# Encoder trunk on one core: the opening's modulation quarters on VectorE, a second early expert half, x in two tiles

## The chip, the core and the metric

The kernel runs on one core of a Trainium2 chip. The metric is the device time of one execution in microseconds (us). The core has a TensorE (PE) for matmuls, its weight loads shown apart as PEld; a VectorE (DVE); a ScalarE (ACT); a GpSimd (POOL); a SyncE (SP), which here issues nearly all loads; and 16 DMA engines that move data between HBM and the on-chip memory. The engines run their own programs and meet only at semaphores. A "slot" below is one fifth of a ring buffer of 5 x 2 MB that holds weights.

## The reference

Two layers on 256 tokens of 1024 channels, all in f32. What matters here is the modulation, which scales and shifts the normed input of each half layer, and the experts.

```python
for l in range(DEPTH):                                   # DEPTH = 2
    mod = jax.nn.silu(c) @ w_ada[l] + b_ada[l]           # (1, 6*1024)
    sh1, sc1, gt1, sh2, sc2, gt2 = jnp.split(mod[:, None, :], 6, axis=-1)
    h = rmsnorm(x, g_mix[l]) * (1 + sc1) + sh1
    x = x + gt1 * mixer(h, ...)                          # conv and latent attention, gated
    h = rmsnorm(x, g_ffn[l]) * (1 + sc2) + sh2
    x = x + gt2 * moe(h, ...)                            # 16 experts, top 2 of one group, and a shared one

def moe(h, ...):
    ...
    a = jax.nn.silu(jnp.einsum('bsd,edf->bsef', h, w_e_gate)) * jnp.einsum('bsd,edf->bsef', h, w_e_up)
    a = a * combine.astype(h.dtype)[..., None]
    routed = jnp.einsum('bsef,efd->bsd', a, w_e_down)
    shared = (jax.nn.silu(h @ w_s_gate) * (h @ w_s_up)) @ w_s_down
    return routed + shared
```

## The kernel before, in words

**The opening (layer 0).** The first product of the layer needs h, and h needs the shift and scale of the modulation. They are made in four quarters of 256 channels. Chunk `("ada", 0, i)` is a 2 MB slot with the columns of quarter i: 256 of the shift and 256 of the scale, one DMA each. `first_products(i)` multiplies them on TensorE with c (its silu, `c_act`): 8 matmuls of 512 columns. ACT copies the row that results out of the accumulator (`first_row_copy`), `first_columns(i)` turns it into columns by 4 tiny matmuls, DVE adds the bias and makes the gain (`first_modulation`), and ACT and DVE each modulate one 128-channel block of the quarter (`first_block`). Then TensorE multiplies the two blocks with the slot `("first", i)` of w_in: `first_unit(i, 0..3)` and `first_latents(i)`. In round i, between unit 1 and unit 2, TensorE also does `first_products(i + 1)`, and behind unit 2 `first_columns(i + 1)`.

**The order of loads.** SP walks through a list of chunks, each of one slot. Chunk n waits until chunk n - 5 has been read (its `freed_by` semaphore), then its DMAs are issued. Ahead of the list SP waits for c, then loads x in one DMA. ACT issues the small loads, among them `load_bias(1)` and `load_bias(2)`, 8 DMAs of 64 KB, right after the squares of x.

**The experts (each layer).** Tokens are gathered per expert into 7 passes (of 2, 2, 4, 2, 1, 1, 4 experts). The gather is done in three groups of columns: passes 0 and 1, passes 2 to 4, passes 5 and 6 (`gather_rest(1)` and `gather_rest(2)` are the second and third), in 8 blocks n each, whose results ACT (even n) and DVE (odd n) modulate into `hE`. For each pass there are `gate_up(i)`, `turn_act(i)`, `down(i)` and `add_tokens(i)`. `turn_weighted` turns the weighted one-hot matrix; ACT reads it (`read_turned`), DVE makes `combT` of it, and then gates the shared expert's down weights (`sdown_sb`). TensorE's program before is `gate_up(0)`, `gather_rest(1)`, `turn_weighted`, `gate_up(1)`, `gather_rest(2)`, `turn_act(0)`, `down(0)`, `gate_up(2)`, and so on. The weights come in the chunks shared, gate/up of pass 0 (second half), gate/up of pass 1 (two), down 0, gate/up of pass 2 (four), down 1, and so on; the first half of pass 0 lies in `early`, a space outside the ring. From pass 2 on the experts are chosen by load, and SP waits for that choice (`order_ready`).

## Time and profile before

| | us |
|---|---|
| median of 3 runs (737.6 to 741.21) | 738.78 |
| the profiled execution | 737.78 |
| its span, first to last instruction | 736.0 |
| TensorE busy | 680.1 (92%) |
| VectorE busy | 366.8 (50%) |
| ScalarE busy | 155.2 (21%) |
| DMA, mean over the span | 290 GB/s |

The span counts from the first instruction; all times in rows are from there. A row of the timeline gives the start, how long the group takes, the engine, the line, the operation, what it writes and reads, how many instructions it merges, and in brackets the idle time ahead of it and what ended it. An f32 matmul stands as two passes, so 8 matmuls are "x16"; a transpose ("turn") is one. The granted clock is 1.00 at the upper of TensorE's two levels (2.4 GHz) and falls towards 0.5 at the lower (1.2 GHz).

### The profile page before, as it was taken

To read this page: it belongs to the slowest core of one execution; us is meant where nothing else is said; L and a number is where in the kernel's file an instruction comes from. 1 tells how busy PE (TensorE), PEld (TensorE's weight loads), DVE (VectorE), ACT (ScalarE), POOL (GpSimd) and SP (SyncE) were. 2 spreads that over 40 slices of the span, in tenths; PEclk is the share of its full clock that TensorE was granted. 3 is DMA by queue.
4 is the path that set the end of the run, shared out by engine and by line. 5 is a ranking of instruction groups with operands and counts; after the bars stand their busy time and mean duration, and the time that the engine had idled before them with its cause. 6 is when DMAs were issued, how large, how long until landed. Compare 5 with 4: busy or idle time off the path is not lost.

```text
span 736.0 us, 8985 instructions
## 1 busy us (share of the span) xinstructions
PE 680.1 (92%) x3322; PEld 455.6 (62%) x3322; DVE 366.8 (50%) x735; ACT 155.2 (21%) x371; POOL 38.4 (5%) x35
## 2 busy tenths in 40 slices
PE   1999998999999999989879999899999999998985
PEld 0677787888746864434336878788875686443432
DVE  2211355768668874255262031867664387525525
ACT  1202241322102242111131112223210224201111
POOL 1000030002011000000000001200200000000000
PEclk9999999999999999999999999999999999999999
DMA  8999332689798977999999253367899437799994
GB/s 262 370 345 401 147 122 106 229 342 356 293 399 329 385 281 263 405 402 394 390 366 389 98 201 115 115 228 285 348 349 407 153 116 226 240 405 401 394 389 174
DMA packets 81607, 213.81 MB, mean 290 GB/s; under 512 B 7374, under 2 KB 16660, under 8 KB 76440
## 3 DMA queue, kind: packets, MB, share of 16 engines
q1 hardware_dynamic: 78432, 211.57, 76.9%
q10 hardware_dynamic: 3128, 1.63, 0.9%
q8 instruction: 28, 0.46, 0.3%
q14 instruction: 19, 0.16, 0.1%
HBM read 212.13 MB, written 1.05 MB: 290 GB/s over the span
## 4 chain that ended last, share of the span: by engine, by line
PE 69%; DMA 10%; DVE 8%; SPq 7%; issue 2%; ACT 2%; POOL 1%; DVEq 0%; ACTq 0%; POOLq 0%
PE psum L1817 25%; PE psum L2232 9%; SPq L630 6%; DMA ring<-in_w_e_up 4%; DMA ring<-in_w_ada 4%; PE psum L1893 4%; PE psum L2083 4%; PE psum L2147 4%; PE psum L1767 4%; PE psum L2096 3%; PE psum L2261 3%; PE psum L2042 2%; PE psum L1938 2%; DVE work L1363 2%; PE psum L2274 2%
## 5 line engine op out<-in xcount | busy, mean ns | idle before, releaser
L1817 PE MATMUL psum<-hT,ring 128*128 128x256 f32 x768 | 170.4, 380 | 0.0
L1817 PEld LDWEIGHTS psum<-hT,ring 128*128 128x128 f32 x768 | 146.3, 191 | 20.8 <-issue 0.8
L2232 PE MATMUL psum<-ring,work 128*32 128x512 f32 (+2 forms) x480 | 96.2, 614 | 11.9 <-DMA ring<-in_w_e_up 11.8
L2232 PEld LDWEIGHTS psum<-ring,work 128*32 128x32 f32 (+2 forms) x480 | 31.5, 132 | 73.4 <-issue 65.1
L1817 PE MATMUL psum<-work,ring 128*128 128x256 f32 x256 | 56.2, 380 | 1.9 <-DVE work L1347 1.1
L2083 PE MATMUL psum<-ring,work 128*128 128x512 f32 (+1 forms) x160 | 56.2, 508 | 1.4 <-DMA ring<-in_w_o 1.4
L1767 PE MATMUL psum<-ident,work 128*128 128x128 f32 (+3 forms) x266 | 40.5, 283 | 15.4 <-DVE work L1335 3.6
L1817 PEld LDWEIGHTS psum<-work,ring 128*128 128x128 f32 x256 | 48.4, 190 | 10.1 <-DVE work L1347 2.0
L2261 PE MATMUL psum<-ring,work 128*32 128x512 f32 (+2 forms) x256 | 51.3, 597 | 2.1 <-ACT work L1043 1.1
L1767 PEld LDWEIGHTS psum<-ident,work 128*128 128x128 f32 (+3 forms) x266 | 30.5, 141 | 35.2 <-issue 16.5
L1363 DVE SCALAR_TENSOR_TENSOR work<-ring,c_act,work 128x2048 f32<-128x2048 f32 x21 | 49.6, 2361 | 2.3 <-DMA ring<-in_w_ada 2.0
L2083 PEld LDWEIGHTS psum<-ring,work 128*128 128x128 f32 x160 | 29.9, 190 | 26.5 <-issue 22.8
L1694 DVE SCALAR_TENSOR_TENSOR w_lat<-psum,slot_weight,gate_rows 128x512 f32<-128x512 f32 x28 | 21.0, 748 | 49.6 <-PE psum L2261 49.6
L704 POOL TENSOR_TENSOR rstd<-mean_sq,minus_half 128x1 f32<-128x1 f32 (+2 forms) x14 | 23.0, 1645 | 367.5 <-DVE mean_sq L1142 195.9
L1025 ACT ACTIVATE y_high<-w_lat 128x512 fp32r<-128x512 f32 x28 | 17.7, 631 | 90.6 <-DVE w_lat L1700 90.6
L1663 DVE SCALAR_TENSOR_TENSOR work<-work,psum 128x256 f32<-128x256 f32 x14 | 5.9, 420 | 60.7 <-ACT work L1030 60.7
L2261 PEld LDWEIGHTS psum<-ring,work 128*32 128x32 f32 (+2 forms) x256 | 16.3, 129 | 29.3 <-issue 25.7
L1363 DVE SCALAR_TENSOR_TENSOR w_lat<-ring,c_act,w_lat 128x2048 f32<-128x2048 f32 x14 | 33.1, 2368 | 0.2
L1893 PE MATMUL psum<-hT,ring 128*128 128x256 f32 x128 | 29.9, 384 | 0.5 <-ACT hT L836 0.5
L2096 PE MATMUL psum<-hT,ring 128*128 128x128 f32 (+1 forms) x192 | 30.1, 313 | 0.0
L2096 PEld LDWEIGHTS psum<-hT,ring 128*128 128x128 f32 x192 | 26.6, 191 | 3.4 <-issue 1.7
L1893 PEld LDWEIGHTS psum<-hT,ring 128*128 128x128 f32 x128 | 23.8, 190 | 7.0 <-issue 3.5
(246 smaller groups left out, 751.6 us busy)
## 6 DMA issues: line engine op xcount, KB each, us to landing
ring<-in_w_ada SPq DMA_DIRECT2D x20, 2048.0 KB, 9.2
ring<-in_w_in SPq DMA_DIRECT2D x12, 2048.0 KB, 10.9
ring<-in_w_e_down SPq DMA_DIRECT2D x16, 1024.0 KB, 12.9
ring<-in_w_e_gate SPq DMA_DIRECT2D x64, 256.0 KB, 6.5
ring<-in_w_e_up SPq DMA_DIRECT2D x64, 256.0 KB, 7.2
ring<-in_w_e_down SPq DMA_DIRECT2D x32, 512.0 KB, 11.7
ring<-in_w_e_gate SPq DMA_DIRECT2D x28, 512.0 KB, 9.6
ring<-in_w_e_up SPq DMA_DIRECT2D x28, 512.0 KB, 10.7
```

The source lines that it names most:

```text
L630: sp.dma_start(dst, src).then_inc(signalled.sem, 16)
L704: gp.tensor_tensor(rstd[:, at], mean_sq[:, at], minus_half[:, at], ALU.pow) \
L1363: ins = nc.vector.scalar_tensor_tensor(out=acc, in0=w[:, k, :], scalar=c_act[:, q, 0:1], in1=acc, op0=ALU.mult, op1=ALU.add)
L1694: nc.vector.scalar_tensor_tensor(out=y[:, at], in0=psum[:, 7 - half, :], scalar=slot_weight[:, i - 1:i], in1=gate_rows[:, 1, at], op0=ALU. ...
L1767: return nc.tensor.transpose(dst, src, ident[0:src.shape[0], 0:src.shape[0]])
L1817: ins = nc.tensor.matmul(psum[:, b, m * S:(m + 1) * S], w[:, q, a + m * P:a + (m + 1) * P], src[:, q, :], start=q == 0, stop=q == k - 1)
L1893: ins = nc.tensor.matmul(psum[:, FIRST_BANK[n], m * S:(m + 1) * S], w[:, k, a + m * P:a + (m + 1) * P], hT[:, q, :], start=q == 0 and m == ...
L2083: ins = nc.tensor.matmul(psum[:, bank, 0:width], merged[:, q, t * P:(t + 1) * P], w[:, q, at:at + width], start=q == 0, stop=q == C - 1)
L2096: ins = nc.tensor.matmul(psum[:, bank, a + at.start:a + at.stop], w_shared[:, m // FC * C + q, m % FC * P:(m % FC + 1) * P], hT[:, q, at], ...
L2147: ins = nc.tensor.matmul(psum[:, bank, 0:at.stop - at.start], part_x[:, t, q * P:(q + 1) * P], onehot[:, t, at], start=start and t == 0, s ...
L2232: ins = nc.tensor.matmul(psum[k * width:(k + 1) * width, 4 + i % 2, :] .rearrange("p (g n) -> p g n", g=2), hE[:, q, i * P + k * width:i * ...
L2261: ins = nc.tensor.matmul(psum[k * width:(k + 1) * width, 7 - half, :], aT[:, q, k * width:(k + 1) * width], w[:, k * FC + q, :], start=q = ...
```

## The change

It has three parts.

1. **The opening.** Only quarter 0 still goes through `first_products`. For quarters 1 to 3 DVE multiplies the eight 128-row blocks of the slot by c and sums them (`scale_first`): 8 operations of 256 columns for the shift half and 8 for the scale half, each linked to the one before. `first_columns` then sums over the partitions by a matmul with ones. The scale half of each quarter has a semaphore of its own. TensorE's program begins with 20 turns of the identity whose result nobody reads (`keep_busy`), and the turning of x and of the parameters stands ahead of `first_products`. SP does not wait for c; x comes in two DMAs, one per tile of 128 tokens, and is squared and normed tile by tile. `load_bias(1)` and `load_bias(2)` move behind the last `first_block` of ACT.
2. **The second early half.** The second half of pass 0's gate/up weights goes into `early[1]`, outside the ring, loaded ahead of the shared expert's chunk (`EARLY_TOO_BEFORE`) once `merged_ready(l, 4)` is there. Its chunk leaves the list. Buffers move to make room (xn, x_squared, x_masked, hE in three groups).
3. **The order of the experts' beginning.** TensorE does `gate_up(1)` right behind `gate_up(0)`, then `turn_act(0)`, two blocks of `gather_rest(1)`, `down(0)`, the other six blocks, `turn_weighted`, `gather_rest(2)`, `gate_up(2)`. ACT and DVE follow: their work on the second and third group, the turned matrix and `sdown_sb` stand in step 1.

The diff, cut to its core:

```diff
-    TURN_BANKS = (5, 6, 7, 6)
+    TURN_BANKS = (4, 5, 4, 5)
...
-        early = part(5128, CHUNK)
+        early = (part(5128, CHUNK), part(12296, CHUNK))
...
-            for part_no in range(1 if i == 0 else 0, n):
+            for part_no in range(n if i else 0):
...
+            chunk(("ada", 0, i), [(C, 0, 0, shift), (C, 0, 2 * P, scale, first_scale_loaded[i])],
+                  first_sums(0, 2 * i) if i else ada_products_done(0))
...
-            sp.wait_ge(c_loaded.sem, 16)
...
+                    if n == number[EARLY_TOO_BEFORE(l)]:
+                        sp.wait_ge(*merged_ready(l, 4))
+                        load(early[1], gate_up_pieces(l, 0, 1), early_loaded[1])
...
+            def scale_first(i):
+                w = slot(("ada", 0, i), C)
+                for k in range(2):
+                    at = slice(k * 2 * P, (k + 1) * 2 * P)
+                    acc = first_acc[:, i, at]
+                    if k == 0:
+                        ve.wait_ge(*loaded(("ada", 0, i)))
+                    else:
+                        ve.wait_ge(first_scale_loaded[i].sem, 16)
+                    link(nc.vector.tensor_scalar(acc, w[:, 0, at], c_act[:, 0, 0:1], None, ALU.mult))
+                    for q in range(1, C):
+                        ins = nc.vector.scalar_tensor_tensor(out=acc, in0=w[:, q, at], scalar=c_act[:, q, 0:1],
+                                                             in1=acc, op0=ALU.mult, op1=ALU.add)
...
-            first_modulation(1)
-            first_block(1)
-            angles()
-            for i in range(2, 4):
+            for i in range(1, 4):
+                scale_first(i)
                 first_modulation(i)
                 first_block(i)
+                if i == 1:
+                    angles()
...
+                pe.wait_ge(*(first_sums(0, 2 * i) if i else first_row(0)))
                 for b in range(4):
+                    ins = nc.tensor.matmul(psum[:, 7, 4 * i + b:4 * i + b + 1],
+                                           (first_acc[:, i] if i else ada_row)[:, b * P:(b + 1) * P],
+                                           ones_f[:, 0:1] if i else pick[:, :], start=True, stop=True)
...
-            first_products(0)
+            keep_busy(20, 7)
+            turn_x(0, 0, [0])
             pe.wait_ge(params_loaded.sem, 16 * 6)
...
-            turn_x(0, 0, [0])
+            turn_x(0, 0, [1])
+            first_products()
             pe.wait_ge(*pick_ready(0))
             first_columns(0)
-            turn_x(0, 0, [1])
...
-                if i < 3:
-                    first_products(i + 1)
...
-                    if i == 0:
-                        gather_rest(1)
-                        turn_weighted()
-                    elif i == 1:
-                        gather_rest(2)
-                        pe.wait_ge(*weights_read(l, 4))
                     if 1 <= i <= STEPS:
                         turn_act(i - 1)
+                    if i == 1:
+                        gather_rest(1, range(2))
...
                     if 1 <= i <= STEPS:
                         down(i - 1)
+                    if i == 1:
+                        gather_rest(1, range(2, C))
+                        turn_weighted()
+                        gather_rest(2)
+                        pe.wait_ge(*weights_read(l, 4))
```

How the order moves on the engines is shown at three places. A row names the line, the operation, the buffers and the shape.

TensorE at the start of the program, before: c is turned, then the eight products of quarter 0 (ring, c_act), the parameters, x, the columns.

```order
L1767 MATMUL psum<-ident,work 128x8
L1856 MATMUL psum<-ring,c_act 32x512 x8
L1767 MATMUL psum<-ident,work 128x62
L1767 MATMUL psum<-ident,work 128x4 x4
L1767 MATMUL psum<-ident,work 128x128 x8
L1864 MATMUL psum<-pick,ada_row 128x1 x4
```

TensorE at the same place now:

```order
L1791 MATMUL psum<-ident,work 128x8
L1791 MATMUL psum<-ident 128x128 x20
L1791 MATMUL psum<-ident,work 128x128 x8
L1791 MATMUL psum<-ident,work 128x62
L1791 MATMUL psum<-ident,work 128x4 x4
L1791 MATMUL psum<-ident,work 128x128 x8
L1884 MATMUL psum<-ring,c_act 32x512 x8
L1893 MATMUL psum<-pick,ada_row 128x1 x4
```

All turns now stand ahead of the products, with 20 turns of the identity ahead of them, and no products of quarters 1 to 3 follow anywhere.

TensorE in the expert stage of layer 0, before: the end of gate/up of pass 0 (L2232), the gather (L2147, one pair of rows per block and part of x), the turned one-hot, gate/up of pass 1, and later down 0 (L2261).

```order
L2232 MATMUL psum<-work 64x512 x8
L2232 MATMUL psum<-ring,work 64x512 x8
L2147 MATMUL psum<-onehot,x_low 128x384 x2
...
L1767 MATMUL psum<-ident,work 128x128 x14
L2232 MATMUL psum<-ring,work 64x512 x16
L2147 MATMUL psum<-onehot,x_low 128x256 x2
...
L1767 MATMUL psum<-ident,work 128x128 x2
L2261 MATMUL psum<-ring,work 64x512 x8
L2232 MATMUL psum<-ring,work 32x512 x32
```

TensorE at the same place now:

```order
L2263 MATMUL psum<-work 64x512 x16
L2263 MATMUL psum<-ring,work 64x512 x16
L1791 MATMUL psum<-ident,work 128x128 x2
L2176 MATMUL psum<-onehot,x_low 128x384 x2
...
L2292 MATMUL psum<-ring,work 64x512 x8
L2176 MATMUL psum<-onehot,x_low 128x384 x2
...
L1791 MATMUL psum<-ident,work 128x128 x14
L2176 MATMUL psum<-onehot,x_low 128x256 x2
...
L2263 MATMUL psum<-ring,work 32x512 x32
```

Gate/up of pass 1 and down 0 moved ahead of nearly the whole gather, so three ring slots are read earlier.

VectorE at the same stage, before: the activation of pass 0 (L1663, L1665), the odd blocks of the second group (L1563), combT (L1675), the next gain, sdown_sb (L1681), the activation of pass 1, the odd blocks of the third group, y of pass 0 (L1694).

```order
L1663 SCALAR_TENSOR_TENSOR work<-work,psum 128x256
L1665 SCALAR_TENSOR_TENSOR work<-work,psum 128x256
L1563 TENSOR_SCALAR work<-psum,gain,mod_cols 128x384 x4
L1675 TENSOR_SCALAR combT<-w_lat 128x512 x3
L1675 TENSOR_SCALAR combT<-w_lat 128x256
L1179 SCALAR_TENSOR_TENSOR gain<-mod_cols,cols 128x8
L1681 TENSOR_TENSOR sdown_sb<-sdown_sb,gate_rows 128x2048
L1663 SCALAR_TENSOR_TENSOR work<-work,psum 128x256
L1665 SCALAR_TENSOR_TENSOR work<-work,psum 128x256
L1563 TENSOR_SCALAR work<-psum,gain,mod_cols 128x256 x4
L1694 SCALAR_TENSOR_TENSOR w_lat<-psum,slot_weight,gate_rows 128x512
```

VectorE at the same place now:

```order
L1688 SCALAR_TENSOR_TENSOR work<-work,psum 128x256
L1586 TENSOR_SCALAR work<-psum,gain,mod_cols 128x384 x4
L1697 TENSOR_SCALAR combT<-w_lat 128x512 x3
L1697 TENSOR_SCALAR combT<-w_lat 128x256
L1185 SCALAR_TENSOR_TENSOR gain<-mod_cols,cols 128x8
L1703 TENSOR_TENSOR sdown_sb<-sdown_sb,gate_rows 128x2048
L1586 TENSOR_SCALAR work<-psum,gain,mod_cols 128x256 x4
L1718 SCALAR_TENSOR_TENSOR w_lat<-psum,slot_weight,gate_rows 128x512
```

Both activations (the first row here ends them) now stand ahead of the gathered blocks, and sdown_sb stands right between combT and the odd blocks of the third group.

## Rows read from the trace of the kernel before

**Rows 1.** The timeline of the first 24 us: start, us, engine, line, operation.

```profile
2.31 0.45 SPq L645 DMA_DIRECT2D x_sb<-in_x  x1
...
6.48 0.29 DVE L1105 TENSOR_SCALAR c_act<-c_tmp 128x256 f32<-128x256 f32 x1
...
15.99 3.64 PE L1856 MATMUL psum<-ring,c_act 128*32 128x512 f32 x16 [12.78 <-DMA ring<-in_w_ada]
...
19.56 1.94 PE L1767 MATMUL psum<-ident,work 62*128 62x62 f32 x13
19.68 0.60 ACT L828 ACTIVATE ada_row<-psum 128x512 f32<-128x512 f32 x1 [10.14 <-PE psum L1856]
...
21.34 0.95 PE L1864 MATMUL psum<-pick,ada_row 128*128 128x1 f32 x8
...
23.73 3.72 PE L1893 MATMUL psum<-hT,ring 128*128 128x256 f32 x16 [0.51 <-ACT hT L836]
```

**Rows 2.** Loads issued in the first 60 us: engine, count, KB each, median us to landing.

```profile
ada_bias<-in_b_ada ACTq DMA_DIRECT2D x8, 64.0 KB, 6.9
```

**Rows 3.** The timeline of the quarters 1 to 3 and the end of the opening.

```profile
30.18 1.92 PE L1856 MATMUL psum<-ring,c_act 128*32 128x512 f32 x16
...
35.57 0.16 DVE L1113 CAST pos_f<-pos_i 128x2 f32<-128x2 int32 x1
...
36.48 2.96 PE L1878 MATMUL psum<-ring,hT 128*128 128x416 f32 x8
...
38.33 0.20 DVE L1133 TENSOR_SCALAR work<-work 128x64 f32<-128x64 f32 x1
...
71.47 3.83 PE L1817 MATMUL psum<-hT,ring 128*128 128x256 f32 x17
```

**Rows 4.** Two linked VectorE operations of 256 columns, and the one on sdown_sb.

```profile
267.26 0.42 DVE L1663 SCALAR_TENSOR_TENSOR work<-work,psum 128x256 f32<-128x256 f32 x1 [0.85 <-ACT work L1030]
267.71 0.42 DVE L1665 SCALAR_TENSOR_TENSOR work<-work,psum 128x256 f32<-128x256 f32 x1
...
276.12 2.29 DVE L1681 TENSOR_TENSOR sdown_sb<-sdown_sb,gate_rows 128x2048 f32<-128x2048 f32 x1
```

**Rows 5.** By stretch: busy us of PE, PEld, DVE, ACT, POOL; clock; DMA share; GB/s.

```profile
30.00:40.00 10.00, 10.00 (x53) 6.62 (x53) 3.27 (x17) 2.74 (x4) 0.00 (x0) 1.00 1.05 362
...
220.00:230.00 10.00, 10.00 (x30) 5.33 (x29) 8.92 (x10) 0.72 (x2) 2.56 (x1) 1.00 0.73 263
...
270.00:280.00 10.00, 9.21 (x53) 5.55 (x53) 5.72 (x9) 4.01 (x16) 0.00 (x0) 1.00 0.46 154
...
290.00:300.00 10.00, 10.00 (x76) 3.29 (x73) 3.52 (x7) 1.99 (x4) 0.00 (x0) 1.00 1.02 396
```

**Rows 6.** TensorE's timeline in the experts of layer 0.

```profile
263.19 3.60 PE L2232 MATMUL psum<-ring,work 128*64 128x512 f32 x16
...
275.01 7.09 PE L2232 MATMUL psum<-ring,work 128*64 128x512 f32 x32
...
290.49 7.07 PE L2232 MATMUL psum<-ring,work 128*32 128x512 f32 x64
...
326.72 8.80 PE L2232 MATMUL psum<-ring,work 128*128 128x512 f32 x16 [3.26 <-DMA ring<-in_w_e_up]
...
361.07 3.60 PE L2232 MATMUL psum<-ring,work 128*32 128x512 f32 x16 [2.02 <-DMA ring<-in_w_e_up]
```

**Rows 7.** The same in layer 1.

```profile
676.89 7.10 PE L2232 MATMUL psum<-ring,work 128*128 128x512 f32 x16 [3.07 <-DMA ring<-in_w_e_up]
...
711.21 1.92 PE L2232 MATMUL psum<-ring,work 128*32 128x512 f32 x16 [3.44 <-DMA ring<-in_w_e_up]
```

**Rows 8.** Loads issued in 292.7 to 293.2 us, columns as in group 2.

```profile
ring<-in_w_e_gate SPq DMA_DIRECT2D x1, 512.0 KB, 7.7
```

**Rows 9.** Loads issued in 258 to 262 us.

```profile
ring<-in_w_e_gate SPq DMA_DIRECT2D x4, 256.0 KB, 3.8
```

**Rows 10.** Waits in 195 to 390 us: us in total, times, longest.

```profile
PEld psum L2096 <- DMA ring<-in_w_s_up: 0.2, 1, 0.2
```

More of the change, by code:

```diff
@@ L307, in trunk @@
         pool = signal("pool_step_done")
[L308 removed]
+        ada_products_done = signal("ada_products_done")
+        first_scale_loaded = [signal(f"first_scale{i}_loaded") for i in range(4)]
+        first_sums = signal("first_rows_scaled_and_summed", 6)
         ada_scaled = signal("ada_rows_scaled")
@@ L513, in trunk @@
             a = i * 2 * P
-            chunk(("ada", 0, i), [(C, 0, k * 2 * P, w_ada[0, :, k * D + a:k * D + a + 2 * P]
-                                   .rearrange("(c p) n -> p c n", p=P)) for k in range(2)],
-                  ada_products_done(0, i + 1))
+            shift, scale = (w_ada[0, :, k * D + a:k * D + a + 2 * P].rearrange("(c p) n -> p c n", p=P) for k in range(2))
+            chunk(("ada", 0, i), [(C, 0, 0, shift), (C, 0, 2 * P, scale, first_scale_loaded[i])],
+                  first_sums(0, 2 * i) if i else ada_products_done(0))
             chunk(("first", i), [(2, 0, 0, w_in[0, a:a + 2 * P, o_cc:o_cc + FIRST_COLS]
@@ L554, in trunk @@
         EARLY_BEFORE = lambda l: ("wo0", l)
+        EARLY_TOO_BEFORE = lambda l: ("shared", l)
         def slot(key, k):
@@ L579, in col, with gathered @@
             return cols[:, PRM[name, l] + i:PRM[name, l] + i + n]
+        def gathered(q, a, n):
+            g = [i for i in range(3) if GATHER[i][0] * P <= a < GATHER[i][1] * P][0]
+            a -= GATHER[g][0] * P
+            return hE_groups[g][:, q, a:a + n]
         def cols_of(g):
@@ L625, in load @@
             def load(slot_at, pieces, signalled):
-                for rows, a, at, src in pieces:
+                for rows, a, at, src, *own in pieces:
                     if callable(src):
@@ L649, in _ @@
                         sp.wait_ge(*qkT_psum(l, NH))
-                        load(early, gate_up_pieces(l, 0, 0), early_loaded)
+                        load(early[0], gate_up_pieces(l, 0, 0), early_loaded[0])
+                    if n == number[EARLY_TOO_BEFORE(l)]:
+                        sp.wait_ge(*merged_ready(l, 4))
+                        load(early[1], gate_up_pieces(l, 0, 1), early_loaded[1])
                 if n >= RING:
@@ L1044, in _ @@
                             .then_inc(aT_ready.sem, 1)
+                        if i == 1:
+                            for n in range(C, 2 * C, 2):
+                                modulate_gathered(n, n % 4)
+                            read_turned()
+                            for n in range(2 * C, 3 * C, 2):
+                                modulate_gathered(n, n % 4)
                         copy_high(i - 1)
@@ L1223, in _ @@
                 mean_square(mean_sq[:, t:t + 1], sumsq[:, t, 0:1], D).then_inc(ms_ready.sem, 1)
-            for t in range(T):
                 norm_tile(0, t + 1, t)
@@ L1562, in modulate_gathered @@
                     ve.wait_ge(*gather_psum(l, n + 1))
-                    nc.vector.tensor_scalar(hE[:, q, at], psum[:, bank, 0:at.stop - at.start], gain[:, l % 2, 1, q:q + 1],
+                    nc.vector.tensor_scalar(hE_groups[g][:, q, :], psum[:, bank, 0:at.stop - at.start], gain[:, l % 2, 1, q:q + 1],
                                             sh_of(l, 1)[:, q:q + 1], ALU.mult, ALU.add).then_inc(hE_dve.sem, 1)
@@ L1683, in _ @@
                             .then_inc(sdown_gated.sem, 1)
+                        for n in range(2 * C + 1, 3 * C, 2):
+                            modulate_gathered(n, n % 4)
                     if i >= 1:
@@ L1767, in turn, with keep_busy @@
                 return nc.tensor.transpose(dst, src, ident[0:src.shape[0], 0:src.shape[0]])
+            def keep_busy(n, bank):
+                for _ in range(n):
+                    turn(psum[:, bank, 0:P], ident[:, :])
             def ada_reduce(s, bank):
@@ L1845, in _, with first_products @@
             pe.wait_ge(*c_ready(0))
-            def first_products(i):
-                pe.wait_ge(*loaded(("ada", 0, i)))
-                w = slot(("ada", 0, i), C)
-                if i:
-                    pe.wait_ge(*first_row(0, i))
+            def first_products():
+                pe.wait_ge(*loaded(("ada", 0, 0)))
+                pe.wait_ge(first_scale_loaded[0].sem, 16)
+                w = slot(("ada", 0, 0), C)
                 for half in range(2):
@@ L2167, in _, with gather_rest @@
                     gather_part(n, FIRST_BANKS[n], x_high, False, True).then_inc(gather_psum.sem, 1)
-                def gather_rest(g):
+                def gather_rest(g, blocks=range(C)):
                     if g == 1:
                         pe.wait_ge(*onehot_ready(l, 2))
-                    for n in range(g * C, (g + 1) * C):
+                    for n in range(g * C + blocks.start, g * C + blocks.stop):
                         if n >= C + 4:
@@ L2219, in gate_up @@
                     for part_no in range(n):
-                        if i == 0 and part_no == 0:
-                            pe.wait_ge(*early_loaded(l, 16 * 4))
-                            w = early
+                        if i == 0:
+                            pe.wait_ge(*early_loaded[part_no](l, 16 * 4))
+                            w = early[part_no]
                         else:
```

97 lines of the change are left out of this document (44 added, 53 removed).

## The prediction

> **What bounds the kernel now.** I read the page first: TensorE is busy for 680 of 736 us, so a change counts only where TensorE stands still, does work that falls away, or runs at its lower clock. Then I read the chain of waits for the places where something else is on it, and the timeline at those places. There are two that this change touches.
>
> The opening. TensorE stands still for 12.8 us until the first quarter of the modulation has landed, at about 15.9 [rows 1]. From there to the first unit, at 23.73, lie 7.7 us: the products (3.64 us), 13 turns (1.94), the columns and the modulation, 2.4 us from the first column to the first unit [rows 1]. Then it is busy without a gap until the opening's end at 71.5; a round takes 36.48 - 23.73 = 12.75 us, with 1.92 us of products in it [rows 1, 3]. The load queue is full all that time, 362 GB/s [rows 5].
>
> The experts. In layer 0 TensorE waits for gate/up weights 3.26 and 2.02 us, and behind each wait runs for a while at half speed: the 16 passes at 326.72 take 8.80 us, where the same 16 take 7.10 in layer 1 [rows 6, 7]. In layer 1 the waits are 3.07 and 3.44 us [rows 7]. What is late is the load queue, and it was not full before: 154 GB/s in 270 to 280 us, while from 290 on it moves 396 [rows 5]. The slots were not free. So weights that could be loaded earlier would pay, and that is what parts 2 and 3 work on.
>
> **Part 1, the start.** SP no longer waits for c, so x is issued about 1.5 us sooner than 2.31 [rows 1]. Eight bias loads of 64 KB, 0.52 MB, leave the stretch ahead of the first quarter [rows 2]; at 362 GB/s [rows 5] they are 1.4 us, and I count 1.2. The first quarter lands at 15.9 - 2.7 = 13.2. TensorE starts its 20 idle turns at 6.8, when c_act is there [rows 1]. A turn costs 1.94/13 = 0.15 us [rows 1], twice that at the lower clock: 3 to 6 us, I take 4.4. With x's 16 turns and the parameters' 5 (3.0 us together at that price) it comes to 14.2, so here the turns are late by a us, not the load. Then the products: 1.9 us at the upper clock [rows 3], 3.6 at the lower [rows 1]. The engine has worked from 6.8 on, so I take 1.9. Copy of the row 0.6, then 2.4 from column to unit [rows 1], with 0.1 between: the first unit at 19.2, 4.5 us sooner. Bounds: 2.8 (lower clock), 5.4 (turns out of the way).
>
> **Part 1, the quarters.** Three times the products leave TensorE: with the steps between them 3 x 1.85 = 5.55 us [rows 3]. In their place each round may wait for VectorE. No row shows this operation on a slot; the nearest is the linked pair of 256 columns, 0.45 us from start to start [rows 4], so 16 cost 7.2 us and a half quarter 3.6. A quarter with its weights is 2 + 1.44 MB and lands every 10 us at 362 GB/s. Quarter 1: its shift half lands at about 20.7, its scale half at 23.6; sums at 24.4 and 28.0. TensorE reaches the columns at 19.2 + 8.4 = 27.6: a wait of 0.4. Quarter 2: VectorE is held by the block of quarter 1 until 30 and by the angles (3.0 us [rows 3]), now between quarters 1 and 2; 33.2 + 7.2 = 40.4 against 38.9 on TensorE: a wait of 1.5. Quarter 3: sums at 49.6, TensorE at 51.5, no wait. Sum: -5.55 + 1.9 = -3.6. Bounds: -5.5 without any wait, -1.5 if the quarters land no sooner than now (quarter 1 then costs 2.6 us of waiting and quarter 2 1.4). The opening gives 8.1 us in all; I call it 8.0. What follows up to 200 us is bound by TensorE and short chains on VectorE and moves along. The eight bias loads now sit on ScalarE behind the last block, some 4 us of issuing; the squares of the latents come up to 1.8 us later there, in the shadow of the four units that TensorE still has to do (7 us), so I count nothing; if ScalarE is held twice as long, 1 us.
>
> By the Trainium skill, "VectorE: DVE Perf Modes", the section on the TRN2 errata, a small operation from the on-chip memory pays a fixed price per instruction and tiles should have 512 elements or more, which speaks against 16 operations of 256. Its table would make one 314 cycles or 0.33 us (an estimate); the measured 0.42 us is longer. With the page's price both waits vanish and the sum is 1.9 us lower; the row decides.
>
> **Part 2 and 3.** Follow the slots of layer 0. Gate/up of pass 0 ends at 266.8 [rows 6]. Before, gate/up of pass 1 ran from 275.0 to 282.1 and down 0 ended at 290.5 [rows 6]; the fourth chunk of pass 2 and down 1 could be issued only behind them. Now pass 1 runs from 266.8 to 273.8 and down 0 is through at 279.1 (0.2 for the turn, 1.4 for two blocks, 3.7). One slot less is taken, since the second half of pass 0 lies outside the ring. So everything up to down 1 is issued by 280 and, at 396 GB/s, has landed by 289. Before, when the next load, gate/up of pass 3, was issued at 292.8, the queue was still busy: its first 512 KB took 7.7 us [rows 8], where pieces issued into a quiet queue take 3.8 [rows 9]: 3.9 us of queue.
>
> Against that, `gate_up(2)` starts a little later. Behind down 0 come six blocks (4.2), the turned one-hot with its waits for ScalarE (2.2) and the third group. Its sixth block waits for an odd block that VectorE modulates only after sdown_sb, 2.29 us [rows 4], which now stands in front: a wait of 1.9. I get 291.3 instead of 290.5, and gate/up of pass 3 issued at 293.2 instead of 292.8. The queue is full from there to the end of the stage, so the last weights, and the end, come 3.9 - 0.4 = 3.5 us sooner in each layer. In layer 0 the half speed behind 3.26 us of waiting (1.7 us) goes or stays hidden behind the next wait; I count nothing. Also there, early[1] stands ahead of the shared expert's weights, for which TensorE already waits 0.2 us [rows 10]. Its 2.1 MB take 5.3 us; the queue has room for them in 220 to 230, where it moves 263 GB/s [rows 5], 3.4 us short of full. So at most 1.9 us overhang, and I take 1.5. In layer 1 that stretch has no such load of the modulation behind it, and I take nothing. Layer 0: -3.5 + 1.5 = -2.0; layer 1: -3.5. Bounds for each: -1.0 (the queue's 3.9 us are mostly landing time of the larger piece) and -7.5 (the queue's lead grows, since it no longer stops in between, and all waits and slow passes go: 3.26 + 2.02 + 1.7 in layer 0, 3.07 + 3.44 in layer 1).
>
> The Trainium skill, "DMA: Bandwidth & Descriptors", the section on bandwidth, wants loads of 1 MB or more and gives 341 GB/s at that size, which speaks against 512 KB pieces for early[1] and x. Here pieces of 256 and 512 KB move at 396 GB/s [rows 5]. At the page's rate the overhang would be 0.9 us longer, and the sum so much less.
>
> **The sum.** -8.0 - 2.0 - 3.5 = -13.5 us on the profiled execution's 737.8, which gives 724.3. The median of the runs lies 1.0 above that execution, so I predict 725; the times below stand against the median too.
>
> **Rivals.**
> - The loads bound the opening: quarters land as now, the first round starts at the lower clock, and the experts gain 1 us each. -2.8 - 1.5 - 2 + 1.5 = -4.8, 734. For it speaks that the queue is full there [rows 5]. Against it: quarter 1, landing ten us behind the first at 26, is used at 30.2 [rows 3], so there is time in hand.
> - The experts' waits vanish: -8.0 - 7.0 + 1.5 - 6.5 = -20.0, 719; with a start at its best and no waits for VectorE it is 716. For it speaks that the queue had 60% of its room free in 270 to 280 [rows 5]. Against: once full, it stays full to the end.
> - Slower: VectorE's operations on a slot cost far more than 0.45 us, because the slots are being filled next door, and TensorE waits for each quarter. A round then lasts 16 p + 2.2 us. At p = 1.2 that is 21.4 us instead of 12.75, three times +8.65, less 4.5 at the start and 5.5 in the experts: +16, 755. It decides from p = 0.87 on. Against it: the linked pair at 0.45 us ran while the queue was moving data too.
> - The change doesn't keep TensorE awake: it stands still again before the products, and they run at the lower clock. That is the lower bound of the start, 727 in all.
> - Little is left: the opening gains 4 us, and the new wait for sdown_sb and the late `gate_up(2)` eat the experts' lead, 735.
>
> **How the numbers follow.** The forecast, from 721 to 730 with the sleeping engine in it, 0.55; the experts' waits vanish 0.2; loads bound the opening 0.12; little left 0.08; slower 0.05. From 715 to 734 most of the first three lie inside, and about two in ten are left out. 0.5% is 3.7 us, about what a measurement of this kernel can tell from no change. The first three are faster by more than that, 0.87; little left is the same, 0.08; slower 0.05.
>
> **What would show it.** The first unit at 19 to 20 us, and the products there in 1.9 us, not 3.6. Rounds of 11 to 12.5 us. The VectorE operations on slots at 0.42 to 0.45 us. The units of cb (the first group of line 1817 before) at 63 to 64 us instead of 71.5. The load rate in the 10 us behind `gate_up(0)` near 400 GB/s. Waits for gate/up weights still there in the last pass, but smaller. It is wrong if the rounds last over 13 us, if `gate_up(2)` starts more than 3 us later in its stage than computed, or if the waits for weights stay as they are.

## The result and the profile after

The median is 734.83 us (728.73 to 735.99, 8 runs) against 740.23 us of the kernel before beside it (737.6 to 742.56, 8 runs): a ratio of 0.991, 95% interval 0.9887 to 0.9933 (the two medians alone give 0.993). By the medians that is 5.4 us faster; forecast were 725 us, 13.5 us faster, and a range that ends at 734. The sign is right, the size is not, and the time lies outside the range. Among the runs below, one execution of sdown_late (736.06 us, at a clock of 0.970) counts as slow and is left out of its ratio.

| | before | after |
|---|---|---|
| profiled execution, us | 737.78 | 734.65 |
| its span, us | 736.0 | 732.9 |
| mean granted clock of TensorE | 0.989 | 0.977 |
| TensorE busy, us | 680.1 | 684.6 |

The third row is the one to stop at. TensorE has lost three times the products (5.8 us) and been given 20 idle turns (4.53 us), and it is busy for 4.5 us longer: the rest of its work takes some 5.8 us more than before. Below are rows from the timeline of the kernel after (columns as in [rows 1]), down to 66.82 the opening, then the first layer's heads and experts, and from 379.11 on the second layer.

```profile
6.85 4.53 PE L1791 MATMUL psum<-ident 128*128 128x128 f32 x20 [3.64 <-DVE c_act L1111]
...
11.17 3.71 PE L1791 MATMUL psum<-ident,work 128*128 128x128 f32 x21
...
14.81 1.93 PE L1884 MATMUL psum<-ring,c_act 128*32 128x512 f32 x16
17.54 1.02 PE L1893 MATMUL psum<-pick,ada_row 128*128 128x1 f32 x8 [0.81 <-ACT ada_row L849]
...
19.46 0.34 DVE L1226 TENSOR_SCALAR work<-ring,c_act 128x256 f32<-128x256 f32 x1
...
19.64 5.38 PE L1923 MATMUL psum<-hT,ring 128*128 128x256 f32 x16 [1.08 <-ACT hT L841]
...
19.83 3.61 DVE L1228 SCALAR_TENSOR_TENSOR work<-ring,c_act,work 128x256 f32<-128x256 f32 x7
...
42.11 1.05 PE L1893 MATMUL psum<-ones_f,work 128*128 128x1 f32 x8 [1.98 <-DVE work L1228]
43.02 3.13 PE L1923 MATMUL psum<-hT,ring 128*128 128x256 f32 x8
45.95 3.53 PE L1908 MATMUL psum<-ring,hT 128*128 128x416 f32 x8
...
66.82 3.40 PE L1846 MATMUL psum<-hT,ring 128*128 128x256 f32 x15
...
112.58 0.64 PE L1791 MATMUL psum<-ident,work 128*96 128x128 f32 x4 [1.82 <-DVE work L1358]
113.91 0.64 PE L1791 MATMUL psum<-ident,work 128*96 128x128 f32 x4 [0.69 <-ACT work L955]
...
232.40 2.05 PE L2125 MATMUL psum<-hT,ring 128*128 128x128 f32 x16 [2.76 <-DMA ring<-in_w_s_up]
...
286.05 0.50 PE L2176 MATMUL psum<-onehot,x_low 128*128 128x256 f32 x2 [1.57 <-DVE work L1586]
...
355.14 3.64 PE L2263 MATMUL psum<-ring,work 128*32 128x512 f32 x16 [3.87 <-DMA ring<-in_w_e_up]
...
379.11 3.67 PE L1791 MATMUL psum<-ident,work 128*128 128x128 f32 x16 [3.04 <-DVE work L1165]
...
473.51 8.89 PE L1846 MATMUL psum<-hT,ring 128*128 128x256 f32 x32
...
708.18 2.61 PE L2263 MATMUL psum<-ring,work 128*32 128x512 f32 x16 [3.44 <-DMA ring<-in_w_e_up]
```

Read the durations against the same work elsewhere. The first unit's 16 matmuls take 5.38 us where they took 3.72 [rows 1]; the 8 behind 42.11 take 3.13 where the same 8 take 1.97 at 30.18 and 55.31; the 32 at 473.51 take 8.89 us where 32 such take 7.07. The engine is busy, but slowly. By stretch, columns as in [rows 5], the granted clock says so:

```profile
20.00:25.00 5.00, 5.00 (x17) 4.10 (x16) 4.64 (x11) 0.00 (x0) 0.00 (x0) 0.68 1.04 401
44.00:49.00 5.00, 5.00 (x14) 3.16 (x13) 4.64 (x12) 0.26 (x1) 0.00 (x0) 0.69 1.05 390
...
220.00:230.00 10.00, 9.64 (x45) 7.46 (x43) 9.26 (x12) 3.91 (x12) 2.56 (x1) 1.00 1.02 408
250.00:255.00 5.00, 5.00 (x35) 4.61 (x34) 3.79 (x9) 3.07 (x5) 0.00 (x0) 1.00 0.03 12
290.00:300.00 10.00, 10.00 (x62) 3.73 (x51) 2.81 (x6) 1.47 (x4) 0.00 (x0) 1.00 0.88 320
...
355.00:360.00 5.00, 4.86 (x20) 1.75 (x21) 0.70 (x2) 0.77 (x2) 0.00 (x0) 0.50 1.04 389
379.00:384.00 5.00, 4.89 (x18) 4.11 (x19) 2.84 (x8) 1.93 (x4) 0.14 (x1) 0.50 0.98 341
471.00:476.00 5.00, 5.00 (x14) 4.14 (x15) 1.36 (x4) 1.61 (x5) 0.00 (x0) 0.50 0.00 0
710.00:715.00 5.00, 5.00 (x17) 3.09 (x14) 0.84 (x2) 0.77 (x2) 0.00 (x0) 0.73 1.05 386
```

Each stretch at the lower level stands behind a pause of TensorE: 0.81 and 1.08 us at 17 to 20, 1.98 at 42, 3.87 at 355, 3.04 at 379, 1.82 and 0.68 ahead of 471, 3.44 at 708. Not every pause has such a stretch behind it: in this same execution the 2.76 us at 232.40 have none (the 16 matmuls take 2.05 us), nor have the 1.82 and 0.69 us at 112 to 114, which are the first layer's pauses at the same place as those ahead of 471.

How far the kernel after is ahead of the one before, place by place:

| place | ahead, us | what happened since the place above |
|---|---|---|
| units of cb, 66.82 for 71.47 | 4.6 | |
| output projection, 200.52 for 206.66 | 6.1 | before had a lower stretch near 121, after none |
| `gate_up(0)`, 255.88 for 259.70 | 3.8 | 2.76 us of waiting for the shared weights |
| last weights of layer 0, 355.14 for 361.07 | 5.9 | the queue's lead, 2.1 |
| second layer's first latents, 382.77 for 386.60 | 3.8 | lower stretches at 355 and 379 |
| second unit behind the heads' first turning in layer 1, 483.97 for 484.52 | 0.6 | lower stretch at 471 |
| last weights of layer 1, 708.18 for 711.21 | 3.0 | the queue's lead, 2.5 |
| span | 3.1 | lower stretch at 710, against shorter last steps |

### The profile page after: what moved, and what is told of

It reads as the page before. It is cut to its first block, busy times and chain, and to the rows that moved or that the text cites. A ratio compares the mean times of both kernels' runs of the same rounds, so it can differ in the third digit from the quotient of the medians.

```text
span 732.9 us, 8973 instructions
## 1 busy us (share of the span) xinstructions
PE 684.6 (93%) x3294; PEld 464.3 (63%) x3294; DVE 388.7 (53%) x783; ACT 153.7 (21%) x368; POOL 38.2 (5%) x35
## 4 chain that ended last, share of the span: by engine, by line
PE 75%; DVE 10%; DMA 8%; ACT 2%; issue 2%; SPq 2%; ACTq 1%; DVEq 0%; POOL 0%; POOLq 0%
PE psum L1846 23%; PE psum L2263 11%; PE psum L2112 7%; PE psum L1791 5%; PE psum L2292 4%; DMA ring<-in_w_e_up 4%; PE psum L2125 4%; PE psum L1923 3%; PE psum L2176 3%; PE psum L2305 3%; DMA ring<-in_w_o 2%; PE psum L2217 2%; PE psum L2071 2%; SPq L639 2%; PE psum L1967 2%
## 5 line engine op out<-in xcount | busy, mean ns | idle before, releaser
L1846 PE MATMUL psum<-hT,ring 128*128 128x256 f32 x768 | 171.7, 382 | 0.0
L1846 PEld LDWEIGHTS psum<-hT,ring 128*128 128x128 f32 x768 | 147.2, 192 | 21.1 <-issue 0.8
L2263 PE MATMUL psum<-ring,work 128*32 128x512 f32 (+2 forms) x448 | 88.0, 618 | 7.7 <-DMA ring<-in_w_e_up 7.7
L2263 PEld LDWEIGHTS psum<-ring,work 128*32 128x32 f32 (+2 forms) x448 | 28.7, 131 | 63.0 <-issue 51.8
L1791 PE MATMUL psum<-ident,work 128*128 128x128 f32 (+3 forms) x266 | 43.2, 296 | 14.8 <-DVE work L1358 3.6
L1791 PEld LDWEIGHTS psum<-ident,work 128*128 128x128 f32 (+3 forms) x266 | 32.4, 148 | 35.7 <-issue 17.5
L2292 PE MATMUL psum<-ring,work 128*32 128x512 f32 (+2 forms) x256 | 50.9, 596 | 0.0
L2292 PEld LDWEIGHTS psum<-ring,work 128*32 128x32 f32 (+2 forms) x256 | 16.1, 129 | 27.0 <-issue 26.4
L1923 PE MATMUL psum<-hT,ring 128*128 128x256 f32 x128 | 32.1, 408 | 1.1 <-ACT hT L841 1.1
L2125 PEld LDWEIGHTS psum<-hT,ring 128*128 128x128 f32 x192 | 26.6, 191 | 6.3 <-DMA ring<-in_w_s_up 3.2
L1923 PEld LDWEIGHTS psum<-hT,ring 128*128 128x128 f32 x128 | 25.8, 204 | 6.1 <-issue 1.3
```

The lines of the kernel that those rows point to most:

```text
L1791: return nc.tensor.transpose(dst, src, ident[0:src.shape[0], 0:src.shape[0]])
L1846: ins = nc.tensor.matmul(psum[:, b, m * S:(m + 1) * S], w[:, q, a + m * P:a + (m + 1) * P], src[:, q, :], start=q == 0, stop=q == k - 1)
L1923: ins = nc.tensor.matmul(psum[:, FIRST_BANK[n], m * S:(m + 1) * S], w[:, k, a + m * P:a + (m + 1) * P], hT[:, q, :], start=q == 0 and m == ...
L2125: ins = nc.tensor.matmul(psum[:, bank, a + at.start:a + at.stop], w_shared[:, m // FC * C + q, m % FC * P:(m % FC + 1) * P], hT[:, q, at], ...
L2263: ins = nc.tensor.matmul(psum[k * width:(k + 1) * width, 4 + i % 2, :] .rearrange("p (g n) -> p g n", g=2), gathered(q, i * P + k * width, ...
L2292: ins = nc.tensor.matmul(psum[k * width:(k + 1) * width, 7 - half, :], aT[:, q, k * width:(k + 1) * width], w[:, k * FC + q, :], start=q = ...
```

## The experiments

Two theories. **Clock:** the work is as forecast; pauses that the change makes, or moves, put TensorE on its lower level, and that eats the gain. **Cost:** the new stages are dearer than forecast, so the pauses are waits for data that nothing fills. In each run the ratio is against the kernel before on the same chip.

| run | median us | ratio, 95% | median granted clock |
|---|---|---|---|
| after | 734.83 | 0.991 (0.9887 to 0.9933) | 0.978 |
| opening_only | 731.95 | 0.9873 (0.9844 to 0.9902) | 0.982 |
| experts_only | 742.05 | 1.000 (0.9978 to 1.0022) | 0.982 |
| fill_open | 729.67 | 0.9839 (0.9808 to 0.9869) | 0.987 |
| fill_late | 727.13 | 0.9812 (0.9783 to 0.984) | 0.994 |
| fill_all | 726.01 | 0.9804 (0.977 to 0.9838) | 0.994 |
| opening_fill | 727.99 | 0.9827 (0.9809 to 0.9845) | 0.995 |
| shared_first | 728.35 | 0.9838 (0.9816 to 0.986) | 0.985 |
| no_keep_busy | 737.07 | 0.9943 (0.9923 to 0.9962) | 0.974 |
| angles_late | 731.27 | 0.9864 (0.9828 to 0.99) | 0.985 |
| sdown_late | 728.0 | 0.981 (0.9771 to 0.9848) | 0.982 |
| keep_shared | 721.23 | 0.9732 (0.9699 to 0.9764) | 0.998 |
| keep_all | 720.14 | 0.9717 (0.9683 to 0.975) | 0.996 |
| before_fill | 737.04 | 0.9932 (0.9907 to 0.9957) | 0.997 |
| fill_all_again | 727.29 | 0.9812 (0.978 to 0.9844) | 0.992 |

**The halves of the change.** opening_only is the kernel after with parts 2 and 3 taken back, experts_only with part 1 taken back; the buffers lie as in the kernel after.

> The opening of the changed kernel alone; the expert layers run in the order of the kernel before. Clock theory (the missing time is TensorE at its lower granted clock behind pauses that the change made): the opening gives the 4.5 us that the changed kernel shows at the first unit of cb, no wait of 2.8 us at the shared expert's first block, total 735 to 737 us. Cost theory (the expert part costs what it gains, the opening is worth more than the changed kernel shows): 732 us or less.

> The second early half and the new order of the gathers alone; the opening is that of the kernel before. By my prediction's own terms (layer 0 2.0 us, layer 1 3.5 us) 734.7 us. By the positions in the changed kernel's trace (2.8 us lost at the shared expert's first block, about 1 us gained behind it in layer 0, 2.6 us in layer 1) 739.5 us.

The opening alone is faster than the whole change, by its median: 731.95 us. The experts alone bring nothing that can be measured (742.05 us beside 741.56; 739.5 was expected from the positions). Here is the opening of opening_only, the same program as above:

```profile
6.82 3.71 PE L1784 MATMUL psum<-ident 128*128 128x128 f32 x20 [3.62 <-DVE c_act L1105]
...
10.37 2.83 PE L1784 MATMUL psum<-ident,work 128*128 128x128 f32 x21
...
13.12 1.93 PE L1877 MATMUL psum<-ring,c_act 128*32 128x512 f32 x16
...
17.96 3.69 PE L1916 MATMUL psum<-hT,ring 128*128 128x256 f32 x16 [1.07 <-ACT hT L836]
...
27.41 1.05 PE L1886 MATMUL psum<-ones_f,work 128*128 128x1 f32 x8 [1.25 <-DVE work L1222]
...
40.25 1.05 PE L1886 MATMUL psum<-ones_f,work 128*128 128x1 f32 x8 [1.98 <-DVE work L1222]
41.17 1.97 PE L1916 MATMUL psum<-hT,ring 128*128 128x256 f32 x8
42.98 2.96 PE L1901 MATMUL psum<-ring,hT 128*128 128x416 f32 x8
...
63.27 7.07 PE L1839 MATMUL psum<-hT,ring 128*128 128x256 f32 x32
```

The same pauses (1.07, 1.98, and one of 1.25 more), and behind them the units take 3.69 and 1.97 us: no lower stretch. cb starts at 63.27, 8.2 us sooner than before, as forecast. In this execution the first products began 1.7 us earlier, behind the same 41 turns, with no wait between the two groups or ahead of the products: the turns take 6.30 us here and 7.96 in the kernel after. So a pause of this size may or may not be followed by the lower level, in the same code. This run missed the 735 to 737 us expected by the clock theory: I had taken the 4.5 us of one trace for the opening's worth. Its number is the one of the cost theory, 732 or less, and by experts_only the experts' part, as made, does cost what it gains. What speaks for the clock are the runs with added work further down.

experts_only shows where the experts' gain goes:

```profile
239.71 2.05 PE L2111 MATMUL psum<-hT,ring 128*128 128x128 f32 x16 [2.78 <-DMA ring<-in_w_s_up]
...
362.03 2.79 PE L2249 MATMUL psum<-ring,work 128*32 128x512 f32 x12 [3.50 <-DMA ring<-in_w_e_up]
```

2.78 us of waiting for the shared weights, and a last wait that grows from 2.02 us [rows 6] to 3.50. From the output projection to the second layer's first latents it is 179.7 us (207.81 to 387.55) where it was 179.9 (206.66 to 386.60).

**Work that nobody reads, in the pauses.** In three places of the opening and four later ones:

```diff
             first_products()
+            fill(6, 0)
             ...
             first_columns(0)
+            fill(9, 6)
...
+                if i == 1:
+                    fill(15, 6)
                 if i < 3:
                     first_columns(i + 1)
...
+                            if i == STEPS - 1 and part_no == n - 1:
+                                pe.wait_ge(*y_read(l, 10))
+                                fill(24, 6)
                             pe.wait_ge(*loaded(("gu", l, i, part_no)))
```

`fill(n, bank)` turns the identity n times into a free bank; the first three places are fill_open, the last, with 24 ahead of layer 1's `turn_x` and 12 and 5 around its `turn_qk(0)`, is fill_late.

> The changed kernel with turnings of the identity, whose results nothing reads, in three pauses of TensorE in the opening: 6 behind the first products, 9 behind the first columns, 15 ahead of the third quarter's columns. Clock theory: the granted clock from 20 to 50 us is 1.00 instead of 0.84, the first 8 unit matmuls take 3.7 us instead of 5.38, the units after the third quarter's columns 1.97 instead of 3.13; cb starts at 63.4 to 64 us instead of 66.82, total 731 to 732.5 us. Cost theory: the pauses are waits for data, cb starts where it did, total 734.8 us or a little more.

> The changed kernel with turnings of the identity in the late pauses alone: 24 in the wait for the last gate and up weights of each layer, 24 ahead of the second layer's first turning, 12 and 5 around the first heads' turning in the second layer. Clock theory: no stretch at the lower clock at 355, 379, 471 and 710 us, total 728 to 731 us. Cost theory: 734.8 us.

> The changed kernel with the turnings of both runs before it, in the opening's pauses and in the late ones. Clock theory: the two gains add up, ratio 0.991 - 0.007 - 0.010 = 0.974 (about 722 us), mean granted clock 0.99 or more. Against it: filling one pause only moves the lower stretch to the next, ratio 0.981 as with the late ones alone.

Added work makes the kernel faster, by 0.7% and 1.0%. In fill_late the late stretches are at the upper level throughout:

```profile
355.00:360.00 5.00, 5.00 (x30) 2.80 (x23) 0.84 (x2) 0.72 (x2) 0.00 (x0) 1.00 1.05 388
376.00:381.00 5.00, 3.56 (x20) 2.58 (x21) 3.38 (x8) 1.93 (x4) 0.37 (x1) 1.00 1.03 398
468.00:473.00 5.00, 5.00 (x25) 4.40 (x24) 1.64 (x5) 1.02 (x4) 0.00 (x0) 1.00 0.00 0
702.00:707.00 5.00, 5.00 (x27) 2.75 (x20) 0.84 (x2) 0.72 (x2) 0.00 (x0) 1.00 1.05 387
```

The two gains don't add up to 0.974. fill_all has executions of 723.0 us at a clock of 0.999 and others up to 730.4 at 0.989: the turnings lessen the lower stretches and don't exclude them. One pause is left unfilled, the wait for the shared weights, and in fill_all's profiled execution the lower stretch is there, where the kernel after has none:

```profile
229.29 3.62 PE L2139 MATMUL psum<-hT,ring 128*128 128x128 f32 x16 [2.82 <-DMA ring<-in_w_s_up]
```

fill_open and fill_all_again have it there too (3.56 and 3.62 us), and so has sdown_late further down, which fills nothing. Filling some pauses does not keep the lower level from another. Whether this pause makes the executions at 0.989 and 0.990 isn't shown; they have no trace. fill_open's profiled execution, too, had its first products early (13.42 us), so its trace alone doesn't prove the fill; its interval lies beside that of the kernel after.

**What the turnings at the start are worth.** no_keep_busy drops `keep_busy(20, 7)`.

> The changed kernel without the 20 turnings at its start. Clock theory: the turnings of x and the first products run at the lower level (products 3.6 us instead of 1.93), the first unit starts 1.5 to 3 us later, ratio 0.994. Against it: the first load's landing sets the start, first unit within 0.5 us, ratio 0.991.

```profile
8.91 4.71 PE L1791 MATMUL psum<-ident,work 128*128 128x128 f32 x21 [5.71 <-DVE work L1165]
13.55 3.40 PE L1884 MATMUL psum<-ring,c_act 128*32 128x512 f32 x16
...
19.86 5.38 PE L1923 MATMUL psum<-hT,ring 128*128 128x256 f32 x16 [1.08 <-ACT hT L841]
```

The products take 3.40 us instead of 1.93, as expected by the clock; this is read from the durations, since the column of the granted clock says 1.00 there. But they also began 1.3 us sooner than in the kernel after, so the first unit stands only 0.2 us later in this execution, as the other theory had it. This execution is the fastest of the run's seven (728.84 us; the others 734.3 to 737.9). By the ratios the turnings are worth 0.3%, give or take 0.3.

**The half's place in the queue.** shared_first is one line:

```diff
-        EARLY_TOO_BEFORE = lambda l: ("shared", l)
+        EARLY_TOO_BEFORE = lambda l: ("gu", l, 1, 0)
```

> The changed kernel with the second early half issued behind the shared expert's weights instead of ahead of them. If the 2.8 us ahead of the shared expert's first block are the half's place in the queue: no wait there, the experts' order known 2.8 us sooner and the loads behind it too, 2 to 3 us faster (ratio 0.987 to 0.988). If the queue sets the end of the layer whatever the start: the wait for the last weights grows by as much, ratio 0.991.

```profile
229.75 2.05 PE L2125 MATMUL psum<-hT,ring 128*128 128x128 f32 x16 [0.54 <-DMA ring<-in_w_s_up]
...
352.03 1.92 PE L2263 MATMUL psum<-ring,work 128*32 128x512 f32 x16 [3.62 <-DMA ring<-in_w_e_up]
```

The wait falls from 2.76 to 0.54 us, and the last weights land 3.1 us sooner (352.03 for 355.14, with the output projection 0.4 us sooner). The queue does not set that end by itself: what the stage starts earlier, it ends earlier. The ratio moves by 0.7%, more than these 3 us; the clock was also higher (0.985).

The loader's waits between 230 and 260 us tell one reason why loading the half early brought so little. It stands still for the experts' order, which the router gives: 11.5 us before, 16.2 after. The columns are us in total, times, longest. Before:

```profile
SPq L639 <- DVE place_i L1549: 11.5, 1, 11.5
```

After:

```profile
SPq L648 <- DVE place_i L1572: 16.2, 1, 16.2
```

The slot that the early half leaves free can't be filled, because the next chunk belongs to a pass whose experts aren't known yet; the queue carries 12 GB/s in 250 to 255 us.

**VectorE's order.** angles_late moves `angles()` from behind quarter 1 to behind quarter 2 (and ScalarE's sine with it); sdown_late moves the product of `sdown_sb` behind the third group's odd blocks.

> The changed kernel with the angles' six VectorE operations and ScalarE's sine behind the third quarter's block instead of the second's. If VectorE's order makes the third quarter's wait: no 1.98 us wait at its columns, no pause and no lower stretch behind it, cb at 63.3 to 64.8 us where the opening's start is as in the changed kernel, ratio 0.986 to 0.988. Against it: the 2.9 us of angles only move the wait to the last quarter, whose sums had 2.5 us to spare; ratio 0.990 to 0.991.

> The changed kernel with VectorE's product of the shared down weights behind the third group's four odd blocks instead of ahead of them. If that product is what the third group waits for: the pauses of 1.57 and 1.37 us in the third group's gathers are gone. If the slots that its passes free then set the queue, the last weights land 1.5 us sooner in each layer, ratio 0.987; if the queue sets the end, the wait for the last weights grows by as much and the ratio stays at 0.991.

```profile
52.66 1.05 PE L1893 MATMUL psum<-ones_f,work 128*128 128x1 f32 x8 [1.98 <-DVE work L1228]
53.58 3.52 PE L1923 MATMUL psum<-hT,ring 128*128 128x256 f32 x8
```

angles_late moves the wait to the last quarter, 1.98 us again, with the lower level again behind it: cb starts at 66.77 as in the kernel after. Expected by the cost theory was a wait of 0.4, since in the kernel after the last sums are there 2.5 us ahead of TensorE; but a TensorE that doesn't stop in quarter 2 gets there at 50.7, 3.8 us sooner than at 54.50, and the sums end at 52.6.

sdown_late has no pause in the third group. Counted from `gate_up(0)`, the last weights come 1.5 us sooner in layer 0 (256.53 to 354.31, 97.8 us; after 255.88 to 355.14, 99.3):

```profile
231.43 3.68 PE L2125 MATMUL psum<-hT,ring 128*128 128x128 f32 x16 [2.77 <-DMA ring<-in_w_s_up]
...
256.53 7.09 PE L2263 MATMUL psum<-work 128*64 128x512 f32 x32
...
354.31 3.62 PE L2263 MATMUL psum<-ring,work 128*32 128x512 f32 x16 [3.47 <-DMA ring<-in_w_e_up]
```

Counted from the shared expert's first block nothing of that is left (122.9 us; after 122.7), because here a lower stretch stands at that block, 3.68 us for 2.05. In layer 1 they come 1.7 us sooner (603.87 to 700.21, 96.3 us; after 610.10 to 708.18, 98.1). That is what was expected if the slots set the queue. The rest of its 7 us against the kernel after is not in the experts: its trace has no lower stretch at 471.

**A version that beats both.** keep_shared is fill_all with shared_first; keep_all adds the two moves of VectorE's work, without the 15 turnings.

> All the turnings, and the second early half behind the shared weights. Clock and queue theories together: ratio 0.975 to 0.977, mean clock 0.995 or more. If the half's place only helped by a pause that fell well: 0.980 as with the turnings alone.

> The same with the angles late (and without the 15 turnings ahead of the third quarter's columns, where no wait is left to fill) and the product of the shared down weights late. Ratio 0.970 to 0.974 if both waits count; 0.976 if the queue sets the end of the experts and the last quarter takes over the wait.

```profile
core 0: 719.0 us, clock 0.998
```

That is the profiled execution of keep_shared. It is 2.7% faster than the kernel before and about 13 us faster than the change as it was made. keep_all can't be told from it.

**What the change is worth when both kernels keep the clock.** before_fill puts the same turnings into the pauses of the kernel before; opening_fill does so for opening_only.

> The kernel before with the same turnings in its own late pauses: in the waits for weights ahead of the fifth pass (24) and of the last pass's last weights (14), ahead of the second layer's first turning (24), around the first heads' turning in both layers (12 and 5). The kernel before has 13.6 us at the lower level ahead of its end, the changed one 30.7: so clock theory 5 to 7 us faster, ratio 0.991 to 0.993, clock 0.995 or more. If the turnings help otherwise than by the clock (more work ahead of waits), as much as in the changed kernel: ratio 0.989.

> The changed kernel with all its turnings once more, beside the kernel before with its own: their difference is what the change is worth when both keep the clock. Opening 8.0 us as forecast, layer 0's experts 0.4 and layer 1's 2.4 us as read from the traces, so 10.8 us; by the forecast's terms 13.5 us; by the changed kernel as it is 5.4 us.

> The opening alone on the kernel before, with the same turnings, and in the experts' two waits for weights (24 ahead of the fifth pass, 14 in the last): so what the expert part is worth when the clock is kept up in both is this run against the last one. By my prediction's terms (5.5 us) 5.5 us slower than that one; by the traces (0.4 us in layer 0, 2.4 us in layer 1) 2.8 us slower; by the expert part's run alone (no gain) as fast.

The kernel before gains 0.7% by its turnings, as expected by the clock (0.991 to 0.993); the 0.989 of the other expectation lies outside the interval. Against it the changed kernel with its own is 0.9932 - 0.9812 = 0.012 faster, 8.9 us, give or take 3.0. Three of its six executions still were at 0.990; in the two profiled ones, both at 0.996, the spans are 735.3 and 723.4: 11.9 us. The opening by itself is worth 0.9932 - 0.9827, 7.8 us, give or take 2.3. The experts come to 0.9827 - 0.9804, 1.7 us, give or take 2.8: 2.8 fits and so does nothing, the forecast's 5.5 does not. They are priced here with the unfilled pause at the shared weights, which opening_fill does not have (0.38 us). With the half behind those weights the same difference, keep_shared against opening_fill, is 0.9827 - 0.9732, 7.0 us, give or take 2.8: that points to the half's place as what the experts' part lacked.

## Why the prediction was wrong

Its terms, one by one.

- **The start, -4.5: nearly right.** Products in 1.93 us at the upper clock (forecast 1.9), first unit at 19.64 (19.2), 4.1 us sooner. The turns took 4.53 and 3.71 us (4.4 and 3.0). In opening_only, with faster turns, the start gave 5.8, more than the best bound of 5.4.
- **The quarters, -3.6: 1.2 us too much.** An operation takes 3.61/7 = 0.52 us from start to start, not 0.45, so a quarter keeps VectorE for 8 us instead of 7.2. The waits are 1.25 and 1.98 in opening_only (forecast 0.4 and 1.5). From first unit to cb it is 45.3 us there instead of 47.7: -2.4. With the start of that execution the opening gave 8.2, and 7.8 by the runs with the turnings, close to the forecast's 8.0; but in that trace by luck, since the start gave 1.3 us too much and the quarters 1.2 too little. The Trainium skill, "VectorE: DVE Perf Modes", the section on the TRN2 errata, warns of small operations; the row is dearer than the 0.33 us estimated from its table. It is dearer than my 0.45, too.
- **"What follows ... moves along": this failed.** The sum priced every stage behind the start at the upper clock. The clock stood in the forecast for one place only, the first products. The new pauses in the opening put TensorE on the lower level twice (3.72 becomes 5.38; 1.97 and 2.96 become 3.13 and 3.53: 3.4 us). Late pauses that were there before, moved in time, lost more at 355, 379 and 471. The kernel before at a clock of 0.985 and the one after at 0.978 differ by 0.007; over the executions of the kernel after, 735.99 us at 0.975 to 728.73 at 0.987, 0.01 is worth 6 us. So this is 4 us of the 8.1 that are missing, by the clock. By the medians of the runs with turnings it is 3.5 (8.9 less 5.4), give or take 3.4, and by their two profiled executions 6.5 (11.9 less 5.4). The experts' terms below lack another 2.7 to 3.2; how the 8.1 divides more closely stays open.
- **"At most 1.9 us overhang, and I take 1.5": too small.** The wait for the shared weights is 2.76 us; shared_first takes away all but 0.54.
- **"The queue is full from there ... 3.5 us sooner in each layer": the size was wrong.** The instructions came as computed: from `gate_up(0)` on, on the time scale of the kernel before, `gate_up(2)` starts at 291.5 (291.3), its wait is 1.57 (1.9), the next weights are issued at 293.6 (293.2), and into a quiet queue: the first piece lands in 4.0 us instead of 7.7 [rows 8], as the profile after shows.

```profile
ring<-in_w_e_gate SPq DMA_DIRECT2D x1, 512.0 KB, 4.0
```

That this met the forecast's 3.8 is luck: those were pieces of half the size [rows 9], and the queue was not quiet there, it moved 406 GB/s in 258 to 259 us. And a quiet queue is not a full one. It moves 320 GB/s in 290 to 300 us where it moved 396 [rows 5], 0.76 MB less or 1.9 us. By its first piece it is 2.9 us ahead on that time scale (297.6 for 300.5). The lead that arrives at the last weights is 2.1 us in layer 0 and 2.5 in layer 1; what takes the rest of it, no run separates. With the overhang, which costs 2.3 us by the table above (6.1 to 3.8), the experts come to 2.3 us instead of 5.5; by the trace of experts_only it is 2.8 (0.2 in layer 0, 2.6 in layer 1).
- **The rivals.** "Little is left", 735 us, has the number. Of its reasons one holds in this trace, an opening of some 4 us, but by the clock and not by the work. The other, the wait for `sdown_sb`, is worth 1.5 us in layer 0 and 1.7 in layer 1 by sdown_late, and the 1.9 of the term already held it. The waits didn't vanish (one went, the last grew to 3.87), the loads didn't bound the opening, and VectorE's operation stayed far below 0.87 us.
- **Its own signs of being wrong.** One round lasted 13.95 us (32.00 to 45.95), over its limit of 13, with a wait of 1.98 and the lower stretch in it. The last pass's waits for weights, which were to be smaller, are 3.87 us (2.02 before) and 3.44 (3.44).

What stays open: why one execution's pause is followed by the lower level and another's isn't. That it hangs on when the pause falls is a reading of these rows; no run varied that moment alone.

## What to carry to other kernels

Look at the granted clock of each stage before pricing what a change does there, and count each new pause of TensorE, of 2 us already, as the pause plus the chance of a slow stretch behind it. Where a pause can't be removed, work that nobody reads may pay, if a bank is free; compare two versions with their pauses filled before judging what their work is worth. Ask of a load brought forward whether its slot can be filled at once, and whether something needed sooner stands behind it: here the slot stood empty, and the shared weights came 2.76 us late.

## What was not expected of the hardware

- TensorE can fall to its lower level behind a pause of 1.98 us, or of 0.81 and 1.08 us close together (granted clock 0.69 and 0.68). The Trainium skill, "TensorE: Matmul & The Clock Gate", the section on a second failure mode, tells of an engine that swings between its levels because of brief idling between groups of matmuls; the rows at 20 and 44 us are of that kind.
- The same pause of 1.98 us was followed by units of 3.13 us in one kernel and of 1.97 us in another with the same opening.
- Executions of one kernel follow the clock closely: 723.04 us at 0.999 to 730.42 at 0.989 in fill_all.
